# Sample attention: score and value products with moving operands of 512 columns, value parts summed by stacked identities

### What does this kernel compute?

```python
# 8 heads; two maps of 64 dimensions each; values of 128
def diff_attend(q, k, v, q_pos, k_pos, lam):
    s = jnp.einsum('bqhmd,bkhmd->bhmqk', q, k, preferred_element_type=jnp.float32) * (ATT_DH ** -0.5)
    s = jnp.where(k_pos[None, :] <= q_pos[:, None], s, -jnp.inf)
    p = jax.nn.softmax(s, axis=-1)
    a = p[:, :, 0] - lam * p[:, :, 1]
    return jnp.einsum('bhqk,bkhe->bqhe', a.astype(v.dtype), v)
...
def attend_sample(q, k, v, lam):
    DB = q.shape[0]
    pk = cache_k[l][page_table].reshape(DB, past_len, ATT_HEADS, 2, ATT_DH)
    pv = cache_v[l][page_table].reshape(DB, past_len, ATT_HEADS, ATT_VD)
    k_all = jnp.concatenate([pk, k], axis=1)
    v_all = jnp.concatenate([pv, v], axis=1)
    return diff_attend(q, k_all, v_all, pos_s, k_pos_s, lam)
```

### Which lines change?

Score products take the keys of four pages at once (512 columns) in place of two (256). Value products take all 128-column heads of half a page side by side (512 columns); each of the four 32-row column groups now holds one of four pages instead of one of four heads, and the parts of a sequence add up in PSUM over its four steps, in two banks kept for that. One DVE copy of both banks per sequence replaces the copy or add per step; a product with four stacked 32x32 identities then sums the four parts, and ACT copies that sum out. All other results of sample attention use the third bank. The output stores move two steps later, and one more constant is loaded.

```diff
-SATT_STEPS = 4 * NSEQ + 12
+SATT_STEPS = 4 * NSEQ + 14
...
             if step[0] == "satt":
-                n = len(place) - main
-                place[key] = (BANKS + n % SBANKS, n // SBANKS)
-                last_in[n % SBANKS] = key
+                b = key[2] if key[0] == "so" else 2
+                place[key] = (BANKS + b, key[1] if key[0] == "so" else other)
+                other += key[0] != "so"
+                last_in[b] = key
...
                 def k_pair(n):
                     if n >= KP:
-                        if (n - KP) % 2 == 0:
-                            pool.wait_ge(s_kp, (n - KP) // 2 + 1)
-                        else:
-                            filled(pool, ("ss", (n - KP) // 2))
+                        filled(pool, ("ss", (n - KP) // 2))
...
                 def v_page(n):
                     if n >= VP:
-                        filled(pool, ("so", (n - VP) // 4))
+                        pool.wait_ge(s_vp, (n - VP) // 4 + 1)
...
+                    if k >= 14 and (k - 14) % 4 == 0 and (k - 14) // 4 < NSEQ:
+                        s = (k - 14) // 4
+                        for f in range(2):
+                            taken(pe, ("so", s, f))
+                        dst = open_bank(pe, ("sr", s))
+                        for f in range(2):
+                            last = nc.tensor.matmul(dst[NS * f:NS * (f + 1), :], stack[:], sparts[:, f * CB:(f + 1) * CB], start=True, stop=True)
+                        fills(last, ("sr", s))
...
-                            for hh in range(2):
-                                for j in range(4):
-                                    h = 4 * hh + j
-                                    last = nc.tensor.matmul(dst[32 * j:32 * (j + 1), e * QB:(e + 1) * QB], qsel[:, s % 2, h, :],
-                                                            skT[:, n % KP, :, h, :], start=hh == 0, stop=hh == 1)
...
+                        four = skT_pages[:, 4 * G % (2 * KP):4 * G % (2 * KP) + 4]
+                        for hh in range(2):
+                            for j in range(4):
+                                h = 4 * hh + j
+                                last = nc.tensor.matmul(dst[32 * j:32 * (j + 1), :], qsel[:, s % 2, h, :], four[:, :, h, :],
+                                                        start=hh == 0, stop=hh == 1)
+                        fills(last, ("ss", G))
...
-                        dst = open_bank(pe, ("so", y))
-                        last_part = y % 4 == 3
-                        for hh in range(2):
-                            c = hh * VD
+                        for f in range(2):
+                            cols = slice(f * CB, (f + 1) * CB)
+                            dst = bank(("so", s, f))
+                            if y % 4 == 0:
+                                open_bank(pe, ("so", s, f))
                             for u in range(4):
                                 n = 4 * y + u
-                                if hh == 0:
+                                if f == 0:
                                     pe.wait_ge(s_svp[n % VP], 16 * (n // VP + 1))
-                                for j in range(4):
-                                    h = 4 * hh + j
-                                    last = nc.tensor.matmul(dst[32 * j:32 * (j + 1), c:c + VD], saT[:, s % 2, n % NPAGES, :],
-                                                            svr[:, n % VP, h * VD:(h + 1) * VD], start=u == 0, stop=u == 3 and not last_part)
...
+                                last = nc.tensor.matmul(dst[32 * u:32 * (u + 1), :], saT[:, s % 2, n % NPAGES, :], svr[:, n % VP, cols],
+                                                        start=y % 4 == 0, stop=y % 4 == 3 and u > 0)
+                            if f == 1:
+                                last.then_inc(s_vp, 1)
...
+                        filled(act, ("sr", s))
+                        if s >= 2:
+                            act.wait_ge(s_sst2[s % 2], 16 * H * (s // 2))
+                        copy(sao[:, s % 2, :], bank(("sr", s))[0:2 * NS, :], ("sr", s))
...
-                        filled(dve, ("so", y))
-                        if y % 4 == 0:
-                            if s >= 2:
-                                dve.wait_ge(s_sst2[s % 2], 16 * H * (s // 2))
-                            takes(nc.vector.tensor_copy(sao[:, s % 2, :], bank(("so", y))[:, 0:QB]), ("so", y))
-                        else:
-                            taken(dve, ("so", y - 1))
-                            takes(nc.vector.tensor_tensor(sao[:, s % 2, :], sao[:, s % 2, :], bank(("so", y))[:, 0:QB], ALU.add), ("so", y))
+                    if k >= 13 and (k - 13) % 4 == 0 and (k - 13) // 4 < NSEQ and quarter == 0:
+                        s = (k - 13) // 4
+                        for f in range(2):
+                            filled(dve, ("so", s, f))
+                        if s:
+                            filled(dve, ("sr", s - 1))
+                        for f in range(2):
+                            takes(nc.vector.tensor_copy(sparts[:, f * CB:(f + 1) * CB], bank(("so", s, f))), ("so", s, f))
...
+            "stacked_identities": np.tile(np.eye(NS, dtype=f), (P // NS, 1))}
```

More of the change, by code:

```diff
@@ L624, in units @@
                 out += [("sq",)]
+            if k >= 14 and (k - 14) % 4 == 0 and (k - 14) // 4 < NSEQ:
+                out += [("sr", (k - 14) // 4)]
             if 0 <= k - 2 < 4 * NSEQ:
@@ L628, in units @@
                 out += [("sa", (k - 8) // 4), ("sb", (k - 8) // 4)]
-            if 0 <= k - 9 < 4 * NSEQ:
-                out += [("so", k - 9)]
+            if 0 <= k - 9 < 4 * NSEQ and (k - 9) % 4 == 0:
+                out += [("so", (k - 9) // 4, f) for f in range(2)]
         return out
-    place, main, last_in = {}, 0, {}
+    place, main, other, last_in = {}, 0, 0, {}
     for step in FRONT + [step for steps, _, _ in BACK for step in steps]:
@@ L695, in tail_phase @@
         idxT = sb("expertsT", [P, 3, P], U32)
-        idx_s, gate_s, w_sT = sb("experts_sample", [P, KS], U32), sb("gates_sample", [P, KS]), sb("w_sampleT", [P, NS])
+        idx_s, gate_s = sb("experts_sample", [P, KS], U32), sb("gates_sample", [P, KS])
         ur, vr = sb("u_rows", [P, RU, D]), sb("v_rows", [P, RV, D])
@@ L713, in tail_phase @@
         qsel = sb("q_by_rows", [P, 2, H, 32])
+        stack = sb("stacked_identities", [P, NS])
+        w_sT = stack
         rowsel, sgn, sel = sb("row_select", [P, 32]), sb("map_sign", [P, 3]), sb("row_weights", [P, 2, 32])
@@ L732, in tail_phase @@
         skT = ur[:].rearrange("p n d -> p (n d)").rearrange("p (n e h c) -> p n e h c", n=KP, e=2, h=H)
+        skT_pages = ur[:].rearrange("p n d -> p (n d)").rearrange("p (n h c) -> p n h c", n=2 * KP, h=H)
         svr, spare = vr[:, 0:VP, :], vr[:, VP:RV, :].rearrange("p n d -> p (n d)")
@@ L737, in tail_phase @@
         sprob, vnew = prob_sample, hrow[0:NDEC, 0, :]
-        sao = hrow[:, 1, 0:2 * QB].rearrange("p (b n) -> p b n", b=2)
+        sparts, sao = hrow[:, 1, :], yg[0:2 * NS, :].rearrange("p (b n) -> p b n", b=2)
         X = B[:].rearrange("p k c -> p (k c)").rearrange("p (i n) -> p i n", i=2)
@@ L763, in tail_phase @@
             "x2", "x2_square", "x2_std", "x2_rstd", "x2_normed", "h2")]
-        s_sq, s_vn, s_kp, s_qs, s_snm, s_snb, s_se, s_srs, s_sel = [g.sem("d_" + n) for n in (
-            "qk_loaded", "v_new", "first_pair_used", "q_by_rows", "neg_max", "exp_bias", "exp", "row_rec", "row_weights")]
+        s_sq, s_vn, s_vp, s_qs, s_snm, s_snb, s_se, s_srs, s_sel = [g.sem("d_" + n) for n in (
+            "qk_loaded", "v_new", "v_pages_used", "q_by_rows", "neg_max", "exp_bias", "exp", "row_rec", "row_weights")]
         s_sst2 = [g.sem(f"d_stored{n}") for n in range(2)]
@@ L783, in tail_phase @@
         s_vx = [g.sem(f"g_v_rows_extra{j}") for j in range(VE - RV)]
-        NCONST = 16 * 13
+        NCONST = 16 * 14
         def filled(eng, unit):
@@ L813, in _ @@
                                  (gbias, g.gm_bsT), (gbias_s, g.gm_bsT_s), (wsT, g.gm_wsT), (wsT_s, g.gm_wsT_s),
-                                 (rowsel, g.row_select), (nmask, g.new_mask), (vgain, g.gm_v_norm_g.broadcast_to([P, P]))):
+                                 (rowsel, g.row_select), (stack, g.stack), (nmask, g.new_mask), (vgain, g.gm_v_norm_g.broadcast_to([P, P]))):
                     sp.dma_start(dst if dst is lower else dst[:], src).then_inc(s_c, 16)
@@ L941, in _ @@
                         background[kind](p, k)
-                filled(sp, ("so", 4 * NSEQ - 1))
+                filled(sp, ("sr", NSEQ - 1))
                 for b in range(2):
@@ L1059, in new_values @@
                     if s:
-                        filled(pool, ("so", 4 * s - 1))
+                        filled(pool, ("so", s - 1, 1))
                     pool.dma_start(vnew, g.z[NP + s * NDEC:NP + (s + 1) * NDEC, ZV:ZV + D]).then_inc(s_vn, 16)
@@ L1083, in satt @@
                             new_values((k - 10) // 4 + 1)
```

(56 more changed lines are left out.)

### What does the profiler show before the change?

One profiled execution on the slowest core, in us unless ns is written; L12 is line 12 of the kernel. 1 busy time (PEld: TensorE's weight loads), 2 busy tenths in 40 slices (PEclk: granted clock), 3 DMA queues, 4 the chain that ended last, 5 costly groups with the idle time before them and its releaser, 6 DMA issues.

```text
span 4438.0 us, 47427 instructions
## 1 busy us (share of the span) xinstructions
PE 2948.6 (66%) x16977; PEld 1816.4 (41%) x16977; DVE 2540.2 (57%) x5637; ACT 583.0 (13%) x1210; POOL 2630.9 (59%) x2513
## 2 busy tenths in 40 slices
PE   5999888689497768858776577756544345333355
PEld 3767556477376534425554355433211112000011
DVE  4568544211699479956744385565467457567411
ACT  2111233201020123421100011001000000000000
POOL 3232523322165677766666577666677677777675
PEclk8999988789698879878888798887766666566566
DMA  6543389997499999999999999999999999999999
GB/s 252 185 146 123 118 279 346 373 343 267 171 406 383 386 406 375 358 391 420 420 408 419 418 421 404 421 420 415 402 375 411 391 412 419 404 420 419 364 417 356
DMA packets 469940, 1582.51 MB, mean 357 GB/s; under 512 B 51782, under 2 KB 109607, under 8 KB 446604
## 3 DMA queue, kind: packets, MB, share of 16 engines
q0 software_dynamic: 351376, 1271.99, 72.4%
q1 hardware_dynamic: 115452, 286.53, 16.8%
q10 hardware_dynamic: 2880, 20.97, 1.3%
HBM read 1523.62 MB, written 55.80 MB: 356 GB/s over the span
## 4 chain that ended last, share of the span: by engine, by line
POOL 28%; DMA 20%; PE 19%; issue 11%; DVE 7%; POOLq 1%; ACT 1%; SPq 0%; DVEq 0%; ACTq 0%
DMA v_rows<-in_peer_v,expertsT 15%; POOL u_rows L1021 13%; POOL v_rows L1035 12%; PE ps_bank L1217 6%; PE ps_y L1386 5%; POOL v_rows_extra L1035 3%; DVE u_rows L2047 2%; DMA u_rows<-in_peer_u,experts 2%; PE ps_bank L1223 2%; DMA v_rows<-in_cache_v 2%; PE ps_bank L1138 1%; PE ps_y L1344 1%; PE ps_bank L1141 1%; DVE neg_max L1639 1%; PE ps_y L1303 1%
## 5 line engine op out<-in xcount | busy, mean ns | idle before, releaser
L2047 DVE CUSTOM_DVE_ANT_0 u_rows<-u_rows,h_rows 128x1024 f32<-128x1024 f32 x1056 | 1290.9, 1224 | 1135.3 <-DMA u_rows<-in_peer_u,experts 962.3
L1021 POOL DMA_INDIRECT u_rows<-in_peer_u,experts x1024 | 1103.8, 1078 | 463.0 <-issue 295.2
L1386 PE MATMUL ps_y<-v_rows,w_columns 128*32 128x512 f32 x3552 | 664.0, 884 | 949.7 <-DMA v_rows<-in_peer_v,expertsT 903.5
L1035 POOL DMA_INDIRECT v_rows<-in_peer_v,expertsT x888 | 954.6, 1075 | 514.6 <-PE ps_y L1386 270.3
L1386 PEld LDWEIGHTS ps_y<-v_rows,w_columns 128*32 128x32 f32 x3552 | 135.1, 140 | 1333.8 <-issue 1331.3
L1217 PE MATMUL ps_bank<-weights,turned_a 128*128 128x256 f32 (+1 forms) x2688 | 614.3, 389 | 19.9 <-DVE u_then_b L1740 10.5
L1217 PEld LDWEIGHTS ps_bank<-weights,turned_a 128*128 128x128 f32 (+1 forms) x2688 | 508.6, 191 | 159.4 <-issue 82.3
L1386 PE MATMUL ps_y<-v_rows_extra,w_columns 128*32 128x512 f32 x672 | 146.0, 1017 | 189.1 <-DMA v_rows_extra<-in_peer_v,expertsT 188.2
L287 PE MATMUL ps_z<-w_in_high,hT_high 128*128 128x512 f32 (+1 forms) x624 | 252.2, 404 | 27.1 <-ACTq L368 12.2
L1223 PE MATMUL ps_bank<-turned_a,weights 128*128 128x256 f32 (+1 forms) x1280 | 268.0, 369 | 0.9 <-ACT turned_a L1409 0.9
L1223 PEld LDWEIGHTS ps_bank<-turned_a,weights 128*128 128x128 f32 x1280 | 229.3, 198 | 62.9 <-issue 37.0
(11 more groups left out here) (262 smaller groups left out, 3753.5 us busy)
## 6 DMA issues: line engine op xcount, KB each, us to landing
u_rows<-in_cache_kT POOLq DMA_DIRECT2D x128, 512.0 KB, 6.1
v_rows<-in_cache_v POOLq DMA_DIRECT2D x128, 512.0 KB, 6.4
weights<-in_w_gates SPq DMA_DIRECT2D x48, 1024.0 KB, 8.2
weights<-in_peer_w_q SPq DMA_DIRECT2D x40, 1024.0 KB, 7.8
w_in_buf<-in_w_in POOLq DMA_DIRECT2D x14, 2048.0 KB, 9.8
weights<-in_w_att_out SPq DMA_DIRECT2D x20, 1024.0 KB, 8.1
weights<-in_w_gm_out SPq DMA_DIRECT2D x20, 1024.0 KB, 7.8
weights<-in_w_out SPq DMA_DIRECT2D x20, 1024.0 KB, 8.1
```

Source lines behind the costliest of these rows:

```text
L1021: pool.indirect_dma_start(ur[:, slot, :], None, g.peer_u, bass.IndirectOffsetOnAxis(ap=col, axis=0)).then_inc(s_ur[slot], 16)
L1035: pool.indirect_dma_start((vx if other else vr)[:, slot, :], None, g.peer_v, bass.IndirectOffsetOnAxis(ap=idxT[:, t % 3, k:k + 1], axis=0) ...
L1386: last = nc.tensor.matmul(ps_y[32 * j:32 * (j + 1), b:b + CB], wcol[:, base:base + 32], (vx if four[j][0] else vr)[:, four[j][1], b:b + CB ...
L2047: nc.vector.tensor_tensor_reduce(ur[:, slot, :], ur[:, slot, :], hrow[:, t % 2, :], 1.0, 0.0, ALU.mult, ALU.add, a[:, s:s + 1]).then_inc(s ...
```

### How fast was the old version?

| | us |
|---|---|
| median of 3 runs | 4454.07 |
| lowest to highest | 4450.77 to 4454.44 |
| span of the profiled execution | 4438.0 |
| PE busy in it | 2948.6 (66%) |
| PE weight loads | 1816.4 (41%) |
| DVE busy | 2540.2 (57%) |
| ACT busy | 583.0 (13%) |
| POOL busy | 2630.9 (59%) |

### What was predicted before the run?

Cache-page DMA was taken to bound the stretch up to 890 us, PE from there on. Terms -2 + 7 + 5 + 15 = +25 us, less 3 us of sums hidden before 890, gave 4476 us, range 4444 to 4508.

### Faster or slower?

Change in run time: +2.6%.

The changed kernel takes 4570.85 us (4565.9 to 4578.05) against 4454.25 us for the kernel before, now the median of four runs: a ratio of 1.026, with a 95% interval of 1.0244 to 1.0276, or 117 us more. The profiled execution took 4567.83 us, with a span of 4565.9 us.

A forecast was written before the change was run, and what follows sets the result against it.

The forecast's parts named there:

- The change acts between 574 and 1131 us.: Stretch where sample attention interleaves with prompt attention and first gate products; claimed as the only place the change acts.
- Longer products save almost nothing: Score and value steps of sample attention: 0.01 to 0.07 us saved for each of 64 steps, 2 us estimated.
- The shared bank: Score, transposed-weight, new-key and sum results share one bank; PE waits for ACT and DVE, 48 us, 15 not hidden.
- Sums by identities: Eight added sums on PE, four instructions each in two column groups, about 0.9 us each, 7 us together.
- longer end of a value step: After the last V page, one column group has all its work left: at most 1 us per step, 5 us.
- The way to the other side: DVE unstopped and larger instructions close PE's small gaps in the PE-bound stretch: some 15 us, 4439 us; faster 0.19.

### Why was the prediction wrong?

It forecast 4476 us, 22 us above before, with a range of 4444 to 4508; 4571 us was measured. The direction was right, the size was not.

The main cause of the measured 117 us is a placement that the prediction did not look at. u_rows and v_rows are the two large buffers in which first the cache pages and then the gathered table rows land. A 128-byte buffer went from ahead of them to behind them, so that they start 128 bytes past a multiple of 256, and the 4096-byte packets into them got longer on the mean (163.3 ns against 160.0). With that move alone the kernel before took 66 us more, and with a move by 256 bytes nothing clear of the noise (4450 against 4446 us); with the buffers put back, in the changed kernel whose new-key products were spread over four column groups, 54 us came back. That is about half of the whole. Without it 51 to 63 us would be left, an estimate by subtraction, still more than twice the 22 us forecast.

- **"The change acts between 574 and 1131 us."** This step failed. 60 of the 128 us between the profiled spans (4438.0 and 4565.9 us) arose behind POOL's first gather of the retrieval stage, which is bound by full DMA engines (share 1.02) that moved 409 to 411 GB/s in place of 417. From that gather to the end the three profiled kernels with shifted row buffers took 3302 to 3304 us, the four others 3241 to 3253 us, whatever else was changed in them. The cause stands in the full diff, in one allocation that moved (the lines shown ahead leave it out); the prediction weighed only the computing lines.
- **Longer products save almost nothing, 2 us.** Right where all pages have landed: 1.92 us for a score step and 1.92 us for such a value step, against 1.93 before, as the columns that stream through the four column groups stayed the same.
- **The new keys' values were left out of the sum.** This step failed too. They went from 16 instructions over four column groups to four of 512 columns in the first group alone: 1.91 us for each half at 1.2 GHz, where 0.65 and 0.42 us stood before, and 27.3 us in place of 8.5 over the whole first stage, the stretch that the prediction names. Behind one of them the next branch product took 10.04 us against 7.17, at a clock of 0.71 in place of 1.00. Spreading them over the four groups gave back 20 to 25 us.
- **The shared bank: 48 us of waits, of which 15 on the path.** Right in mechanism, mis-sized: with only the bank plan changed (value products in two banks, all other results of sample attention in the third) the kernel took 26 us more (4475 against 4449). The waits for ACT were about as long as thought (0.8 us on the mean, 1.4 at most, 17.7 us in all). What failed is the overlap, that most of them hide under waits for cache pages up to 890 us. Its rows begin at 790; from 574 to 790 PE had been busy for 195 of 216 us (lines below). And with the bank plan alone the first branch product began 18 to 24 us late, so most of the loss arose where it was held to be hidden. The lower clock behind the waits was not in the sum either; what it costs by itself was not measured.
- **Sums by identities 7 us, longer end of a value step 5 us.** PE spent 10.3 us on the sums in the first stage (4.6 and 5.7 us in its two parts). After a last page landed, a value step's last ten instructions took 3.2 to 3.6 us at four places and 1.9 us at three, where 40 instructions took 1.3 to 2.4 us before. On all value products PE was busy for 34 us more and waited 30 us less for V pages, 4 us net. What these cost the whole was not measured alone; 17 us are left for them and the rest.
- **The way to the other side, 15 us faster as PE's small gaps close**, did not come about: from the first branch product to the end of the stage PE was idle for 22 of 237 us before and for 26 of 272 us after.

The windows of the kernel before from 574 to 790 us (stretch, its length, busy time of PE, of its weight loads, of DVE, ACT and POOL, PE's clock, DMA share, GB/s):

```profile
574.00:680.00 106.00, 94.55 (x780) 60.68 (x780) 52.29 (x176) 42.75 (x110) 31.74 (x60) 0.84 0.93 335
680.00:790.00 110.00, 100.38 (x1190) 66.69 (x1189) 45.99 (x153) 36.12 (x92) 43.93 (x84) 0.88 0.91 332
```

The Trainium skill, page "DMA: Bandwidth & Descriptors", section "How a descriptor splits into AXI transactions", says that a descriptor is cut into pieces of 256 bytes that begin at multiples of 256, and that one with a shifted start pays for unused bytes of its first piece. By that page a 4096-byte packet with a start shifted by 128 bytes would be 132 beats of 32 bytes in place of 128, 3% more, an estimate. This case's trace agrees in direction: with the small buffer alone moved the mean rose by 2.1% (160.0 to 163.4 ns). It does not agree packet by packet: 45% of those packets still took 159 ns, and the 8192-byte packets into the weights' buffer, which starts at byte 192480 in every kernel, 224 past a multiple of 256, took 309 ns at all three percentiles before. Here it is the landing side that is shifted, which the page does not single out; why the packets get longer stays open.

### What carries over to other kernels?

Read the allocations in a diff as closely as its arithmetic: where a kernel is bound by full DMA engines, a small buffer that moves ahead of or behind a large one can cost more than the change itself, and moving one by 256 bytes instead of 128 was free here. When products are regrouped over column groups, count the columns of each group, small remainder products included: four rows in one group took as long as four full pages in four. And give results that follow one another in PE's order different banks; here 17.7 us of short waits for one shared bank came with a loss of 26 us.

### What did the runs show of the hardware that was not expected?

- A buffer's start in on-chip memory shows in the packet times of DMA: 4096-byte packets between 2000 and 3000 us took 159, 160 and 168 ns (tenth, fiftieth and ninetieth percentile) into buffers 128 bytes past a multiple of 256, and 159 ns at all three into buffers at a multiple of 256.
- It spills over to other packets: the 8192-byte weight packets of the same stretch, whose buffer did not move, rose from 309 ns at all three percentiles to 309, 315 and 321 ns in the kernel with only the small buffer moved, while the gathers shared the engines with them.
- In the kernel before, a shifted start shows where most of the traffic goes there. v_rows_extra, a third buffer of the gathers from 3851 us on, starts at 151520 in every kernel, 224 past a multiple of 256. In six full stretches of 10 us in which over 70% of the gathers went to it, 45 to 65% of the 4096-byte packets took 159 ns (means 160.6 to 161.7 ns); in the ten with none it was over 99% of them. Which stretch a gather falls in is an estimate, from its issue and the 9.0 us that it takes to land in the median.
- PE stayed at 1.2 GHz (granted clock 0.50 for 7.4 us) while it worked without a gap, on value products in all four column groups by turns with products in one; it had waited twice, 0.81 and 0.69 us, ahead of that. At the end of another sequence, where the same products followed straight on other products at 2.4 GHz, the clock was 1.00 throughout (1.04 us for the same new-key products).
